# A fused hybrid encoder layer on 8 cores: the rows for the output projection transposed by DMA in place of TensorE

## What was changed

W0 leaves TensorE and VectorE. It becomes one `dma_start_transpose` on SyncE's queue per tile, from the mixed rows straight to one of two buffers `oT`, which alternate by tile; TensorE's W1 and the writers of the rows wait on its semaphores. Both tiles of a query group have their W0 put ahead of all other filler of that group, and W1 is held back for `W0_AHEAD` attention steps after the last W0 issue; other filler is taken meanwhile, or none. `FILL` goes from 0.32 to 0.3. In the MLP's beginning both last transposes stand at piece 0 and the W1 pieces at 5 and 8 (before 3 and 7). Some small constant tiles move into memory that the front stage alone uses, which makes room for the second buffer.

```diff
@@ -122,7 +122,7 @@
 
 
 SUBS = {"W1": 4, "W2": 4, "SP": 2}
-COST = {"KV": 0.45, "U": 0.45, "F": 0.25, "O": 0.7, "W0": 0.5, "W1": 0.435, "W2": 0.435, "SK1": 0.45, "SK2": 0.45,
+COST = {"KV": 0.45, "U": 0.45, "F": 0.25, "O": 0.7, "W1": 0.435, "W2": 0.435, "SK1": 0.45, "SK2": 0.45,
         "SS": 0.5, "SP": 0.45, "SSN": 0.5, "SPN": 0.45, "UP": 1.73, "DN": 6.9}
 
 
...
@@ -216,6 +216,16 @@
 def tile_fill(p, q):
 
     return back_events(p) + back_events(q) + [("WC", q)]
+
+
+def next_piece(cur, n, ready):
+
+    if not (cur[0][0] == "W1" and cur[0][2] == 0 and n < ready):
+        return cur.pop(0)
+    for i, e in enumerate(cur):
+        if e[0] not in ("W0", "W1", "W2", "WB", "WC"):
+            return cur.pop(i)
+    return None
 
 
 def place_rows(w, p, q):
@@ -261,7 +271,8 @@
     return out
 
 
-FILL = 0.32
+FILL = 0.3
+W0_AHEAD = 7
 XL_BEHIND = 4
 
 UNITS = [1, 1, 2, 1, 2, 1, 2, 2, 2, 2, 1]
@@ -289,9 +300,9 @@
             units = [e for j in sample[:n] for e in j]
             w = merge(w, units) if gi > 0 else w + units
             del sample[:n]
-        back.append((last_of[gi] + 9, place_rows(expand(w), p, q)))
+        back.append((last_of[gi] + 9, expand([("W0", p), ("W0", q)]) + place_rows(expand(w), p, q)))
     assert not sample
-    back.append((end0 + 20, expand(back_events(0) + [("WC", 0)])))
+    back.append((end0 + 20, expand([("W0", 0)] + back_events(0) + [("WC", 0)])))
 
     timed = {}
 
@@ -317,6 +328,7 @@
         at_step(end0 + 17 + 5 * i, ("WD", i))
     done = 0.0
     hold = 0
+    ready = 0
     cur = []
     if True:
         for i, n in enumerate(range(len(steps))):
@@ -360,12 +372,15 @@
                     else:
                         done = max(done, target - 0.6)
                         break
-                ev = cur.pop(0)
+                ev = next_piece(cur, n, ready)
+                if ev is None:
+                    done = max(done, target - 0.6)
+                    break
                 done += ev[4]
                 tl.append(ev)
                 if ev[0] == "W0":
 
-                    hold = n + 2
+                    ready = n + W0_AHEAD
                 if ev[0] == "SSN":
                     hold = n + 4
                 if ev[0] == "SR":
@@ -383,8 +398,8 @@
         tl += w
     tl += [(d[0][0], d[0][1], 0, True, 0.0) for d in sorted(late, key=lambda d: d[1])]
     p, q = TILES[-2:]
-    fin = {2: [("W0", p)], 3: [("W1", p)], 4: [("W2", p), ("WB", p)], 5: [("W0", q)], 6: [("WC", p)],
-           7: [("W1", q)], 8: [("W2", q), ("WB", q)], 11: [("WC", q)]}
+    fin = {0: [("W0", p), ("W0", q)], 5: [("W1", p)], 6: [("W2", p), ("WB", p)], 8: [("WC", p), ("W1", q)],
+           9: [("W2", q), ("WB", q)], 12: [("WC", q)]}
     for gp in range(NT // 4 + 1):
         tiles = ffn_tiles(gp)
         nxt = ffn_tiles(gp + 1)
...
@@ -513,22 +528,16 @@
 
     C = {k: sb("k_" + k, v.shape, CONST_DT.get(k, F32)) for k, v in consts.items() if k not in FRONT_CONSTS}
     nbias = C["nbias"]
-    wg4 = sb("wg4", [128, 256], BF16)
-    bg_in = sb("bg_in", [128, 2])
-    nbg = sb("nbg", [128, 2])
-    ggla = sb("ggla", [128, 128])
     gsub8 = sb("gsub8", [128, 128])
     gpm = sb("gpm", [128, 1024])
     gpre = sb("gpre", [128, 1024])
     neg_lam = sb("neg_lam", [128, 1])
-    lam_s = sb("lam_s", [128, 4])
     coef = sb("coef", [128, 1])
     c_eps = sb("c_eps", [128, 1])
     c_one = sb("c_one", [128, 1])
     stat = [sb("stat%d" % i, [128, 16]) for i in range(4)]
     wstat = [sb("wstat%d" % i, [128, 8]) for i in range(4)]
     est = [sb("est%d" % i, [128, 32]) for i in range(4)]
-    agT = [sb("agT%d" % i, [128, 128], BF16) for i in range(2)]
     qTs = sb("qTs", [128, 4, 4, 2, 16], BF16)
     kTn = sb("kTn", [128, 4, 64], BF16)
     Vsn = sb("Vsn", [64, 4, 129], BF16)
@@ -608,11 +617,17 @@
     lam_tmp = at("lam_tmp", [128, 128], F32)
     gu_in = at("gu_in", [128, 256], F32)
     gs_in = at("gs_in", [128, 128], F32)
+    wg4 = at("wg4", [128, 256])
+    ggla = at("ggla", [128, 128], F32)
+    agT = [at("agT%d" % i, [128, 128]) for i in range(2)]
+    bg_in = at("bg_in", [128, 2], F32)
+    nbg = at("nbg", [128, 2], F32)
+    lam_s = at("lam_s", [128, 4], F32)
     a_end = cur[0]
     front_end = a_end
     cur[0] = c0_
     oc = [at("oc%d" % i, [128, 1024]) for i in range(4)]
-    oT = at("oT", [128, 8, 128])
+    oT = [at("oT%d" % i, [128, 8, 128]) for i in range(2)]
     yt = at("yt", [128, 1024], F32)
     xre = at("xre", [128, 1024], F32)
     fT0 = at("fT0", [128, 8, 512])
@@ -728,6 +743,11 @@
 
         b, c = use[key]
         eng.wait_ge(gfree[b], c + 1)
+
+    def rows_transposed(eng, o):
+
+        i = posW[o]
+        eng.wait_ge(S["wt%d" % (i % 2)], 16 * (i // 2 + 1))
 
     def tok(a, o):
         nt = ntok(o)
@@ -856,26 +876,15 @@
                         ins = pe.matmul(bank[b][:, h * 128:(h + 1) * 128], lhsT=qz[:, h, :], rhs=Sbf[o % 2][:, h // 2, :],
                                         start=False, stop=True, skip_group_check=True)
                 full(ins, b)
-            elif kind == "W0":
-                nt = ntok(o)
-                if o == 0:
-                    pe.wait_ge(S["sfs"], 8)
-                    pe.wait_ge(S["glz"], 16)
-                else:
-                    pe.wait_ge(S["eoc"], 2 * (place[(o - 1) // 2] + 1))
-                    pe.wait_ge(S["gl%d" % slot[o]], 16 * (nth[o] + 1))
-                for kc in range(8):
-                    ins = pe.transpose(bkb[b][:, kc, 0:nt], ocs(o)[0:nt, kc * 128:(kc + 1) * 128], ident[0:nt, 0:nt])
-                full(ins, b)
             elif kind in ("W1", "W2"):
                 nt = ntok(o)
                 n = 0 if kind == "W1" else 1
                 if k == 0:
                     if posW[o] == 0:
                         pe.wait_ge(S["wout"], 16)
-                    freed(pe, ("W0", o))
+                    rows_transposed(pe, o)
                 for kc in range(2 * k, 2 * k + 2):
-                    ins = pe.matmul(bank[b][0:nt, :], lhsT=oT[:, kc, 0:nt], rhs=Wout[:, kc, n * 512:(n + 1) * 512],
+                    ins = pe.matmul(bank[b][0:nt, :], lhsT=oT[posW[o] % 2][:, kc, 0:nt], rhs=Wout[:, kc, n * 512:(n + 1) * 512],
                                     start=kc == 0, stop=kc == 7, skip_group_check=True)
                 if last:
                     full(ins, b)
...
@@ -1395,11 +1404,6 @@
             elif kind == "BG":
                 dve.wait_ge(S["adone"], 1)
                 dve.memset(aSm[:, :, :], 0.0).then_inc(S["szero"], 1)
-            elif kind == "W0":
-                i = posW[o]
-                if i >= 1:
-                    done(dve, ("W2", ord_W0[i - 1]))
-                dve.tensor_copy(oT[:, :, 0:nt], bkb[b][:, :, 0:nt])._wait_ge(gfull[b], c + 1).then_inc(gfree[b], 1)
             elif kind in ("W1", "W2"):
                 i = posW[o]
                 n = 0 if kind == "W1" else 1
@@ -1522,7 +1526,8 @@
                     if hp == 0:
                         dve.wait_ge(S["adone"], 1)
                     if gi >= 2:
-                        done(dve, ("W0", TILES[2 * gi - 3]))
+                        rows_transposed(dve, TILES[2 * gi - 4])
+                        rows_transposed(dve, TILES[2 * gi - 3])
                     dve.wait_ge(S["epr"], hp + 1)
                     for k_i in range(4):
                         h, qt = 2 * (hp % 2) + k_i // 2, k_i % 2
...
@@ -1834,6 +1839,17 @@
                 xb, xc = xr_use[o]
                 sp.wait_ge(S["wy"], posW[o] + 1)
                 sp.dma_start(out=rows(x1s, o), in_=xrb[xb][0:ntok(o), :]).then_inc(S["x1st%d" % xb], 16)
+            elif kind == "W0":
+                i = posW[o]
+                if o == 0:
+                    sp.wait_ge(S["sfs"], 8)
+                    sp.wait_ge(S["glz"], 16)
+                else:
+                    sp.wait_ge(S["eoc"], 2 * (place[(o - 1) // 2] + 1))
+                    sp.wait_ge(S["gl%d" % slot[o]], 16 * (nth[o] + 1))
+                if i >= 2:
+                    done(sp, ("W2", ord_W0[i - 2]))
+                sp.dma_start_transpose(out=oT[i % 2][:, :, 0:ntok(o)], in_=ocs(o)[0:ntok(o), :]).then_inc(S["wt%d" % (i % 2)], 16)
             elif kind == "LF":
                 load_f(0)
             elif kind == "FN":
```

More of the change, by code:

```diff
@@ L177, in back_events @@
 def back_events(o):
-    return [("W0", o), ("W1", o), ("W2", o), ("WB", o)]
+    return [("W1", o), ("W2", o), ("WB", o)]
 def sample_jobs():
@@ L410, in timeline @@
     return place_residual_loads(tl), steps
-BANKED = ("T", "A", "C", "KT", "U", "U2", "F", "KV", "O", "W0", "W1", "W2", "QK", "V", "R", "Q2", "K2", "V2",
+BANKED = ("T", "A", "C", "KT", "U", "U2", "F", "KV", "O", "W1", "W2", "QK", "V", "R", "Q2", "K2", "V2",
           "SK1", "SK2", "SS", "SP", "SSN", "SPN", "UP", "DN")
@@ L447 @@
     + ["ql0", "ql1", "gl0", "gl1", "gl2", "gl3", "glz"]
-    + ["wbn", "wag", "wsum", "wln", "wr", "wy", "xr0", "xr1", "x1st0", "x1st1"]
+    + ["wt0", "wt1", "wbn", "wag", "wsum", "wln", "wr", "wy", "xr0", "xr1", "x1st0", "x1st1"]
```

(4 more changed lines are left out.)

## The program it belongs to

```python
def layer_forward(x, S0, past_k, past_v, ...):
    z = rms(x, g_pre_mix) @ w_in
    q_g, k_g, v_g, r_g, a_g, q_d, k_d, v_d = jnp.split(z, SPLITS, axis=-1)
    gate = jax.nn.log_sigmoid(a_g @ w_gate_up + b_gate) / GLA_TAU
...
    S_new, o_g = gla_scan(S0, qg, kg, vg, gg)            # 4 heads of 128: 512 columns
    o_g = rms(o_g, g_gla_out) * jax.nn.silu(rg)
...
    o_d = diff_attend(q_d, keys, vals, ..., lam, slopes)  # 4 heads of 128: 512 columns
    o_d = rms(o_d, g_subln) * (1.0 - lam_init)
    o = jnp.concatenate([o_g, o_d], axis=-1)              # the mixed rows, 1024 columns
    x = x + rms(o @ w_out, g_post_mix)
    f = rms(x, g_pre_ffn)
    f = jnp.square(jax.nn.relu(f @ w_ff_up)) @ w_ff_down
    return x + rms(f, g_post_ffn), ...
```

## The kernel as it stood

| | |
|---|---|
| median of 3 runs | 2101.76 us (2097.62 to 2103.6) |
| the profiled execution's own time | 2095.65 us |
| its span, slowest core (7) | 2094.1 us; cores 2086.3 to 2094.1 us |
| granted TensorE clock, means of the cores | 0.989 to 0.993 |
| busy, share of the span | TensorE 96%, ScalarE 56%, VectorE 48%, GpSimd 10% |
| chain of waits that ended last, by engine | TensorE 88%, VectorE 4%, ScalarE 3%, issue 2%, DMA 2% |

### Its profile

How to read it: one execution, slowest core, us unless ns; L and a number is a source line. 1 busy time by engine, 2 the same in 40 slices (tenths; PEclk the granted TensorE clock), 3 DMA queues, 4 the chain that set the end, 5 groups by cost and what they waited for, 6 DMA issues and landing times.

```text
span 2094.1 us, 45630 instructions; the slowest of 8 cores (2086.3 to 2094.1 us)
## 1 busy us (share of the span) xinstructions
PE 2005.8 (96%) x16910; PEld 1109.8 (53%) x16910; DVE 1011.0 (48%) x1889; ACT 1177.4 (56%) x2250; POOL 212.7 (10%) x295
## 2 busy tenths in 40 slices
PE   4999999999999999998898999999999999999998
PEld 2666666665666566665455444444444444444444
DVE  3666666665556646666454533333332423332322
ACT  3677777668888898887788432323232323232322
POOL 3232222321011101100000000000000000000000
PEclk9999999999999999999999999999999999999999
DMA  9633333325355555631449724040504050313111
GB/s 290 178 108 109 102 102 102 110 89 122 72 102 102 114 102 114 108 73 62 118 112 185 149 74 102 16 126 16 126 2 119 21 118 24 87 55 86 51 39 46
DMA packets 138740, 200.70 MB, mean 96 GB/s; under 512 B 76896, under 2 KB 97696, under 8 KB 137632
## 3 DMA queue, kind: packets, MB, share of 16 engines
q1 hardware_dynamic: 97680, 162.13, 25.7%
q0 software_dynamic: 40848, 35.66, 12.4%
HBM read 164.39 MB, written 60.49 MB: 107 GB/s over the span
## 4 chain that ended last, share of the span: by engine, by line
PE 88%; DVE 4%; ACT 3%; issue 2%; DMA 2%; SPq 1%; DVEq 0%; ACTq 0%
PE ps L989 22%; PE ps L976 21%; PE ps L963 12%; PE ps L785 10%; PE ps L1007 7%; PE ps L776 5%; PE ps L878 5%; DMA s_S32s<-sg 2%; ACT s_PT L1036 2%; PE ps L1012 1%; PE ps L912 1%; DVE s_accS L1494 1%; PE ps L757 1%; PE ps L889 1%; PE ps L868 0%
## 5 line engine op out<-in xcount | busy, mean ns | idle before, releaser
L1036 ACT ACTIVATE s_PT<-ps,s_k_btab 128x1024 bf16<-128x1024 f32 (+1 forms) x544 | 568.3, 1085 | 97.1 <-PE ps L1007 77.4
L976 PE MATMUL ps<-s_fT,s_Wup 128*128 128x512 bf16 (+1 forms) x2304 | 455.2, 359 | 2.6 <-ACT s_rst L1191 1.3
L989 PE MATMUL ps<-s_Wdn,s_upT 128*128 128x512 bf16 (+1 forms) x2112 | 457.3, 379 | 0.1
L963 PE MATMUL ps<-s_KV,s_PT 128*128 128x130 bf16 x4224 | 340.1, 224 | 21.3 <-DVE s_accS L1494 20.1
L976 PEld LDWEIGHTS ps<-s_fT,s_Wup 128*128 128x128 bf16 x2304 | 209.2, 98 | 245.9 <-issue 5.5
L989 PEld LDWEIGHTS ps<-s_Wdn,s_upT 128*128 128x128 bf16 (+1 forms) x2112 | 207.4, 98 | 248.3
L1191 ACT ACTIVATE s_rst<-ps 128x512 f32<-128x512 f32 (+1 forms) x288 | 158.5, 555 | 283.8 <-PE ps L976 277.3
L963 PEld LDWEIGHTS ps<-s_KV,s_PT 128*128 128x128 bf16 x4224 | 250.8, 99 | 125.7 <-issue 120.1
L1554 DVE TENSOR_TENSOR s_upT<-s_rst 128x512 bf16<-128x512 f32 (+1 forms) x288 | 182.6, 639 | 246.7 <-ACT s_rst L1191 245.8
L785 PE MATMUL ps<-s_Win,s_hT 128*128 128x512 bf16 (+1 forms) x1056 | 245.8, 381 | 5.6 <-POOL s_Win L1611 4.8
L1205 ACT ACTIVATE s_rst<-ps 128x512 f32<-128x512 f32 (+1 forms) x66 | 39.4, 597 | 329.5 <-PE ps L989 329.5
(11 more groups left out here) (168 smaller groups left out, 1791.6 us busy)
## 6 DMA issues: line engine op xcount, KB each, us to landing
s_xin<-xp SPq DMA_DIRECT2D x32, 512.0 KB, 4.0
s_x1r<-x1s SPq DMA_DIRECT2D x32, 512.0 KB, 5.3
s_xres<-x1s SPq DMA_DIRECT2D x32, 512.0 KB, 5.2
yp<-s_yf SPq DMA_DIRECT2D x32, 512.0 KB, 2.9
s_wst<-win SPq DMA_DIRECT2D x5, 2048.0 KB, 27.7
s_xre<-xp SPq DMA_DIRECT2D x19, 512.0 KB, 4.1
x1s<-s_xre SPq DMA_DIRECT2D x19, 512.0 KB, 3.3
kp<-s_kf SPq DMA_DIRECT2D x32, 256.0 KB, 3.7
```

The costliest lines, as they stand in the source:

```text
L963: ins = pe.matmul(bank[6 + qt][:, s * VW:(s + 1) * VW], lhsT=pt[:, s, q0:q0 + 128], rhs=Vat(h, 2 * m + t), start=m == 0 and t == 0 and s == 0,
L976: ins = pe.matmul(bank[b][:, 0:ntk], lhsT=Wup[:, kc, c_ * 128:(c_ + 1) * 128], rhs=fT[gp % 2][:, kc, 0:ntk], start=kc == 0, stop=kc == 7, ...
L989: ins = pe.matmul(bank[b][0:nt, :], lhsT=upT[:, c_, kk * 128:kk * 128 + nt], rhs=Wdn[c_ // 8][:, c_ % 8, n * 512:(n + 1) * 512], start=c_ ...
L1036: act.activation(out=PT[n % NPT][:, :, 0:w], in_=ps[:, 2 + 2 * sl:4 + 2 * sl, 0:w], func=AF.Exp, bias=C["btab"][:, bi:bi + 1])._wait_ge(S[ ...
```

## A guess before measuring

TensorE was taken to bound the attention stage; -33.4 us for removed work and waits, +5 for late landings and +4 for steps without filler gave -24.4, so about 2077 us, range 2066 to 2094.

## On the chip

The edit cost 3.6% of the run time.

The changed kernel takes 2175.06 us (median of 4, 2167.79 to 2177.67) against 2099.97 us before: a ratio of 1.0356, 95% interval [1.0338, 1.0374]. It is 75 us slower where some 23 us faster was forecast. (In all comparisons here, executions in which the cores of one die ran at a visibly lower clock than the other die are left out.)

What follows compares the result with a forecast made beforehand.

Steps and rivals of the forecast that it cites:

- TensorE bounds the attention stage, so what leaves it comes off the end: Attention stage: TensorE busy 701 of 740 us, so time removed from its stream shortens the kernel almost one for one.
- 33.4 in all: TensorE in attention: at most 33.4 us saved, from 20.7 of transposes, 1.7 idle before them, 11.0 waiting for VectorE's copy.
- The projection's first half (W1) can be held back seven steps for the DMA at almost no cost: Attention filler: seven steps of 1.36 us give some 9.5 us of cover, so most transposes land in time.
- 4 us for steps without filler: Attention steps without filler: TensorE and ScalarE nearly level, TensorE waits for exponentials; 4 us charged.
- The DMA transposes land in 6 to 12 us and late ones cost 5 us: DMA during attention, engines 43 to 60% busy: landing expected in 6 to 12 us, 5 us charged for late ones.
- strongest counter-case: DMA queues: transposes land after 20 us or more, delay loads, W1 waits 2 us per tile; about 2135 us; slower 0.09.

## Afterwards

### Why the prediction was wrong

The kernel became 75 us slower (2175 against 2100 us) because the new order of the work costs about 45 us and the DMA transposes about 39 us, while leaving out the old transposes freed only 9 us. Step by step, each number the difference of two kernels' times, as a share of 2100 us, good to some 5 us:

| step | us |
|---|---|
| TensorE transposes and VectorE copies left out, old order | -9 |
| the place of the transpose (W0) moved to the head of its group, filler budget FILL 0.3 | 0 |
| the first half of each projection (W1) held back 7 attention steps, other filler pulled ahead | +45 |
| 33 DMA transposes issued, only the last three projections wait for theirs | +30 |
| the first 30 projections wait too | +9 |

**TensorE bounds the attention stage, so what leaves it comes off the end: wrong in size, and the first failed step.** The forecast booked 20.7 us of transposes, 1.7 us ahead of them and 11.0 us of waiting for copies, 33.4 in all. With just these left out in the old order, the kernel took 2083 to 2092 us against 2093 to 2102. By that run's trace the idle time of TensorE was 2090.0 - 1994.8 = 95.2 us against 88.3 before, although 12.7 us of waits had gone: 19.6 us had come in their place. Waits for the exponentials had gone from 5.9 to 19.1 us and those for VectorE's copy of the accumulators from 20.1 to 24.7. The remaining work took 9.7 us longer (1994.8 against 2005.8 - 20.7).

Two things can be told apart in the 19.6 us. Up to 950 us the waits for exponentials rose from 2.2 to 5.5 us and those for the accumulators from 9.8 to 13.1. There ScalarE was 85 to 88% busy in the kernel before, and at 9 of the 47 head boundaries (where one head's attention ends and TensorE needs its accumulators copied) that had TensorE filler, the transposes had been all of it; the second kind of wait came 26 times in place of 19. From 950 us on the waits for exponentials rose from 3.7 to 13.6 us, and there the cause is another one: ScalarE itself stood 8.3 us at two residual loads, and TensorE 2.75 and 4.84 us right behind it. Since that kernel still has SyncE wait at the transposes' place, 9 us may be a few us less than the transposes alone are worth, some 8 us at most by these two waits. That waits move was measured; why the granted clock gives less of it back is not separated from the idle time itself.

The stage was also read too wide. Its last scores start at 1165 us, and the stretches that the forecast added up run to 1260, so a step lasts 708 / 544 = 1.30 us and not 1.36, and ScalarE was 612 of 735 us busy, 83% and not 79%.

**The projection's first half (W1) can be held back seven steps for the DMA at almost no cost: wrong, and the largest miss.** The forecast saw the hold as cover for the transposes, charged 4 us for steps without filler, and never priced what the order does to the other filler. While the first half of a projection is held, the changed program takes pieces of the sample streams' attention out of turn. Counted in the event lists, the first cache tile's transposes moved from attention step 35 to step 12, the second tile's scores from 26 steps behind its transposes to 4, and 48 head boundaries of 63 had filler, about as before (49), so bare boundaries are not the cause. In kernels that neither transpose these rows nor move them, holding the projection back made the difference between 2090 and 2133 us (at most 3.3 us of it the projection's wait for SyncE, which went with the hold). In the traces of the two, 2085.3 and 2129.4 us long, idle time rose by 30.4 us: 12.8 us of it waits for cache tiles that had not landed, 8.6 us for VectorE's copies of their transposes and 2.3 us for ScalarE's exponentials of these pieces; the kernel without the hold shows 0.2 us of all this. The other 13.7 us are the same work at a lower granted clock (busy 2008.3 against 1994.6 us).

**The DMA transposes land in 6 to 12 us and late ones cost 5 us: the median right, the cost wrong.** They landed in 5.9 us at the median and 21.7 at most, and TensorE waited 43.6 us for six of them on the slowest core, 21 to 34 us on the others. Yet letting the first 30 tiles go without waiting brought back only about 10 us, as most of the idle time turned up elsewhere. With only the last three projections waiting, the transposes still cost 30 us with the hold and 31 us without. Of these, TensorE's waits at the last three made 14.4 and 14.9 us (medians of the eight cores): they run between the last attention steps and the first MLP pieces, where the forecast gave them no term of their own. That these idle microseconds count in full is inferred, from TensorE being the bound of the MLP behind them; no run took them away.

The other half is what the transposes do by being there. A transpose took about 2.5 us of all 16 DMA engines against 0.9 us for a plain copy of the same bytes (medians of the cores), its issue held SyncE, and the loads behind it came late: one residual load took 18.5 us where 5.2 is the median, and stopped ScalarE, and TensorE behind it, for over 19 us. Without the transfers the same place cost ScalarE 2.6 to 10.8 us, with them 8.1 to 19.3. The forecast had named crowding as its strongest counter-case, at 2135 us, as a sum of the projection's own waits, some 2 us for each tile; that loads come late is what was seen, the size and the victims were not. Plain copies in their place gave 2155 us, transposes 2175, none 2133: half of the price or a little more is that of any transfer of this size with its wait at this place, the rest that of the transposing form.

The Trainium skill, Advanced Engine Details and Errata, X-Bar Transpose (TRN2), has transposing DMAs as fast as regular ones. The runs here disagree in the conditions of this kernel: on core 0 the transposes' median landing was 5.6 us, the plain copies' 4.2, and their engine time stood at 2.5 to 0.9 us. The measurement decides.

The queues share the same engines: while the hardware queue's time grew from 532.5 to 616.5 us, the software queue, with unchanged 35.66 MB, took 279 us against 260 before and 262 in the run without transfers (medians of the eight cores). The Trainium skill, DMA: Bandwidth & Descriptors, Issuing engines are not separate DMA queues, says that transfers interleave on the same 16 engines whichever engine issued them; the traces agree.

**The clock was left out.** Mean granted clock of the attention stage on the slowest core fell from 0.98 to 0.93; it was 0.94 with the held-back order and no transfers at all. Of the 82.0 us between the two spans, 71.8 are idle time and 30.9 the same instructions run more slowly, against 20.7 us of instructions removed. After a 6.05 us wait, groups of eight matmuls took 1.05 us in place of 0.63 for some five microseconds. A forecast that charges a wait with its length alone is short by 30.9 / 71.8 = 43% here.

**The tail stays a part of it.** The longest single wait, 15.0 us at the sample tile, whose projection followed its transpose with no step between, looked like an easy cause. With nine steps of cover there, and later places for the last two, the ratio was 1.039 against 1.036: no gain. But the cover did not remove the waits at the last three projections (9.4 us at the median of the cores against 10.2), so that run does not price them; only the 15.0 us were the slowest core's own.

What stays open: how the 45 us of the hold divide between pieces pulled too early and steps left empty has only the traces' evidence (23.7 of 30.4 us idle are waits of pulled pieces); holding without pulling ahead was not tried, so that division stays an inference. Nor was a kernel run that issues the transposes and waits for none of them, or one in which SyncE does not wait at their place; and in the kernels whose first 30 projections do not wait, SyncE waits for an earlier transpose's landing before each issue, whose part in the 30 and 9 us was not separated. Which transfer delays which inside the DMA engines was not isolated either.

### What to carry to other kernels

When work leaves a bounding engine whose neighbour is nearly as busy, run the kernel with that work left out before anything is built to replace it: here that kernel was 9 us faster, not 33, and any replacement would have had to be nearly free. Cover for a slow producer that is gained by reordering must be priced at the pieces that move, by their own loads and copies, not only at the one that waits. And a DMA placed on queues that already carry 50% load is paid by those who share them; look at the other engines' waits, at the last tiles, which nothing covers, and at the granted clock behind each wait, before the new transfer's own median.

### What was unexpected in the hardware

- A DMA transpose of 128 x 1024 bf16 took about 2.5 us of the 16 DMA engines, a plain copy of the same bytes about 0.9 us (shares times spans, medians of the eight cores, over the kernel before), and brought 34334 / 33 = 1040 more packets; the copy brought 142.
- Issuing can block: in the changed kernel one issue of the new transposes kept SyncE 10.1 us where their median is 1.6, and in the kernel that does not hold the projection back one of the MLP's transposes kept it 14.3 us, so everything behind them in that queue goes late too.
- At 487.95 us in the changed kernel, beside 6 cache loads and 2 transposes in flight (median landing 22.7 and 19.4 us), TensorE stood 4.0 us with nothing in the profile that it waited for. What held it is not shown by any run here.
